# A projection-interleaved RWKV-7 decoder step: the turn's small-product visits regrouped, the output projection's two halves alternated

**Profiler page.** The page is one execution under the profiler, slowest core; times in us unless marked ns, Lnnn a source line. Parts: engine busy times, 40 slices in busy tenths (PEclk is TensorE's granted clock), DMA queues, the critical chain, the costliest instruction groups (busy, mean ns, idle before and its releaser), DMA issues. The chain is left out here.

```text
span 3109.8 us, 79318 instructions
## 1 busy us (share of the span) xinstructions
PE 2965.5 (95%) x33831; PEld 2750.2 (88%) x33831; DVE 1719.6 (55%) x2533; ACT 1071.7 (34%) x1802; POOL 402.5 (13%) x811
## 2 busy tenths in 40 slices
PE   5999999999997999999999999999999999997997
PEld 5998998988987899889899899899899898996997
DVE  4365545646545566566476575575575664665323
ACT  4332432433322234233243243243243242343332
POOL 2201001001003012012022021021021020110100
PEclk8999999999998999999999999999999999998998
DMA  3423424325333222222132122132132222222432
GB/s 103 113 69 121 127 61 149 104 55 175 92 103 98 60 68 71 57 71 66 49 82 61 52 76 71 43 85 68 47 82 54 63 71 60 68 70 79 156 89 94
DMA packets 368510, 255.32 MB, mean 82 GB/s; under 512 B 19380, under 2 KB 347568, under 8 KB 366256
## 3 DMA queue, kind: packets, MB, share of 16 engines
q1 hardware_dynamic: 342560, 184.18, 21.6%
q0 software_dynamic: 25600, 66.02, 6.7%
HBM read 212.69 MB, written 37.45 MB: 80 GB/s over the span
## 5 line engine op out<-in xcount | busy, mean ns | idle before, releaser
L204 PE MATMUL psum<-act_hi,w_hi 128*128 128x280 f32 (+2 forms) x5184 | 1585.7, 306 | 27.0 <-DVE w_lo L190 19.9
L206 PE MATMUL psum<-act_hi,w_lo 128*128 128x280 f32 (+2 forms) x5184 | 1513.8, 292 | 0.0
L205 PE MATMUL psum<-act_lo,w_hi 128*128 128x280 f32 (+2 forms) x5184 | 1512.2, 292 | 1.5 <-issue 1.5
L204 PEld LDWEIGHTS psum<-act_hi,w_hi 128*128 128x128 f32 (+1 forms) x5184 | 979.5, 189 | 91.1 <-issue 38.2
L205 PEld LDWEIGHTS psum<-act_lo,w_hi 128*128 128x128 f32 (+1 forms) x5184 | 979.3, 189 | 6.2 <-issue 2.7
L206 PEld LDWEIGHTS psum<-act_hi,w_lo 128*128 128x128 f32 (+1 forms) x5184 | 978.7, 189 | 0.0
L190 DVE TENSOR_TENSOR w_lo<-raw,w_hi 128x1024 fp32r<-128x1024 f32 (+1 forms) x324 | 396.2, 1223 | 260.9 <-ACT w_hi L182 252.1
L182 ACT CAST w_hi<-raw 128x1024 fp32r<-128x1024 f32 (+1 forms) x324 | 339.5, 1048 | 41.4 <-DMA raw<-in_w_out_dram 13.0
L1667 POOL DMA_DIRECT2D out_s_rwkv_dram<-arena x128 | 77.6, 614 | 1417.9 <-ACT arena L1815 1246.8
L2126 PE MATMUL psum<-arena 64*64 64x64 f32 x9984 | 211.2, 224 | 28.1 <-DVE arena L1954 15.2
L2126 PEld LDWEIGHTS psum<-arena 64*64 64x64 f32 x9984 | 185.3, 134 | 59.4 <-issue 59.1
(11 more groups left out here) (333 smaller groups left out, 3213.2 us busy)
## 6 DMA issues: line engine op xcount, KB each, us to landing
raw<-in_w_in_dram SPq DMA_DIRECT2D x288, 512.0 KB, 4.5
arena<-in_state_gla_dram POOLq DMA_DIRECT2D x32, 512.0 KB, 5.2
out_s_gla_dram<-arena POOLq DMA_DIRECT2D x32, 512.0 KB, 3.5
raw<-in_w_out_dram SPq DMA_DIRECT2D x32, 512.0 KB, 4.6
ob_dram<-arena POOLq DMA_DIRECT2D x16, 280.0 KB, 3.2
arena<-ob_dram POOLq DMA_DIRECT2D x16, 280.0 KB, 4.9
m_dram<-arena POOLq DMA_DIRECT2D x16, 280.0 KB, 2.6
act_lo<-m_dram SPq DMA_DIRECT2D x1, 4200.0 KB, 16.9
```

What stands on the lines that cost most here:

```text
L204: pe.matmul(out, hi, act_hi[:, k, cols], start=(k == 0), stop=False)
L205: pe.matmul(out, hi, act_lo[:, k, cols], start=False, stop=False)
L206: mm = pe.matmul(out, lo, act_hi[:, k, cols], start=False, stop=(k == KT - 1))
```

**Starting point.**

- median of 3 runs: 3108.12 us (3104.93 to 3116.43)
- the profiled execution's own time: 3111.31 us
- its span: 3109.8 us
- TensorE busy: 2965.5 us, 95%
- VectorE busy: 1719.6 us, 55%
- ScalarE busy: 1071.7 us, 34%
- mean granted TensorE clock: 0.983

**Task.**

```python
z = h @ w_in                                   # 2048 wide input, every weight tile used once
r, k, v, decay, a = ...                        # per head of 64
def step(S, inp):                              # 32 heads, RWKV-7
    sa = einsum('nhvk,nhk->nhv', S, a_t)
    S = S * w_t + sa[..., None] * b_t + v_t[..., None] * k_t
    return S, einsum('nhvk,nhk->nhv', S, r_t)
m = sigmoid(ga) * oa + sigmoid(gb) * ob
x = x + rms_norm(m @ w_out) * norm_post        # output projection, 2048 x 2048
```

**Patch.** In the turn, the sample states and the last chunk's V rows land in other banks, and the second group of grams comes before the first V transposes. One run of 7 and one of 2 steps become one run of 9, with the V, gram and A row products behind it in one visit. The last chunk's transpose of `b_k` moves ahead of `run(6)`. The inverse's first product group joins the visit that starts it, followed by `run(4)`, and the pairs (t2, x2) and (t_d, n_d) now signal apart from the product that grows the inverse: the squares signal before `run(2)`, and the growth product signals after it. VectorE's low-part splits move between these waits. In the output projection the two halves of a tile alternate from step to step over four banks, a tile is evacuated wholly before the next weights are split, and its transposes come at steps 7 and 17 of the next tile. The last tile keeps its halves one after the other.

```diff
--- before.py
+++ after.py
...
+
+            def two_halves(self, pe, t, banks, first, tokens, whole):
+
+                pe.wait_ge(self.lo.sem, self.lo.at(0, 2 * t + 2))
+                if t > 1:
+                    pe.wait_ge(self.evacuated.sem, self.evacuated.at(0, 2 * t - 2))
+                    pe.sem_inc(waited.sem, 1)
+                for n in range(2 * KT):
+                    half, k = (n // KT, n % KT) if whole else (n % 2, n // 2)
+                    cols = slice(first + half * tokens, first + (half + 1) * tokens)
+                    hi, lo = w_hi[t % 2][:, k, :], w_lo[t % 2][:, k, :]
+                    out = bank[banks[half]][:, 0:tokens]
+                    pe.matmul(out, hi, act_hi[:, k, cols], start=(k == 0), stop=False)
+                    pe.matmul(out, hi, act_lo[:, k, cols], start=False, stop=False)
+                    mm = pe.matmul(out, lo, act_hi[:, k, cols], start=False, stop=(k == KT - 1))
+                    if k == KT - 1:
+                        mm.then_inc(self.half.sem, 1)
+                    yield
...
+                    nc.scalar.copy(s8, bank[5].rearrange("p (s v) -> p s v", s=NSEQ)).then_inc(s8_ready.sem, 1)
...
-                        cs, src = (slice(4 * g, 4 * g + 4), bank[4 + g]) if g < 2 else (slice(NF, NC), bank[4][:, 0:P])
+                        cs, src = (slice(4 * g, 4 * g + 4), bank[4 + g]) if g < 2 else (slice(NF, NC), bank[3][:, P:2 * P])
+                        if g == 2:
+                            act.wait_ge(gram_read.sem, gram_read.at(i, 3))
                         nc.scalar.copy(uv[C:P, cs, :], src[C:P].rearrange("p (c k) -> p c k", k=P)).then_inc(v_read.sem, 1)
                         act.wait_ge(v_read.sem, v_read.next(i))
                     pd.split_hi(act, i, mine, 5)
...
-                    for g in range(3):
+                    for g, b, signal in ((2, 4, bk8_read), (0, 2, mine), (1, 3, bk_read)):
                         n = 8 if g < 2 else 2
-                        signal = bk_read if g == 2 else mine
-                        nc.scalar.copy(slots[:, 8 * g:8 * g + n, 0:C], bank[2 + g][:, 0:n * C].rearrange("p (s k) -> p s k", k=C)).then_inc(signal.sem, 1)
+                        nc.scalar.copy(slots[:, 8 * g:8 * g + n, 0:C], bank[b][:, 0:n * C].rearrange("p (s k) -> p s k", k=C)).then_inc(signal.sem, 1)
                         act.wait_ge(signal.sem, signal.next(i))
...
-                    for n, out in enumerate((x2, n_d, x2)):
-                        act.wait_ge(inv_mm.sem, inv_mm.at(i, n + 1))
+                    for group, out in ((1, x2), (2, n_d), (4, x2)):
+                        act.wait_ge(inv_mm.sem, inv_mm.at(i, group))
                         to_sbuf(out, 6, inv_a)
...
-                    pd.split_lo(dve, i, mine, 5)
...
+                    def grown(group):
+
+                        dve.wait_ge(inv_mm.sem, inv_mm.at(i, group))
+                        dve.tensor_copy(inv[:, 0:CROSSED], pair(2, 0, CROSSED).rearrange("p (c t) -> p c t", c=CROSSED)).then_inc(mine.sem, 1)
+                        dve.wait_ge(mine.sem, mine.next(i))
+                        tt(inv[:, CROSSED:NC], inv[:, CROSSED:NC], pair(2, CROSSED, NC - CROSSED).rearrange("p (c t) -> p c t", c=NC - CROSSED),
+                           ADD).then_inc(inv_b.sem, 1)
+                        dve.wait_ge(inv_b.sem, inv_b.next(i))
+                    dve.wait_ge(inv_mm.sem, inv_mm.at(i, 1))
+                    both(lambda c, b: dve.tensor_copy(t2[:, c, :], b(4)), inv_b)
+                    pd.split_lo(dve, i, mine, 5, halves=(0,))
+                    dve.wait_ge(inv_mm.sem, inv_mm.at(i, 2))
+                    both(lambda c, b: dve.tensor_copy(t_d[:, c, :], b(4)), inv_b)
+                    grown(3)
+                    pd.split_lo(dve, i, mine, 5, halves=(1,))
+                    grown(5)
+                    grown(6)
...
-                    if not last:
-                        pd.split_lo(dve, i, mine, 6, halves=(0,))
                     for n in range(2):
 
-                        dve.wait_ge(inv_mm.sem, inv_mm.at(i, 5 + 2 * n))
+                        dve.wait_ge(inv_mm.sem, inv_mm.at(i, 7 + 2 * n))
                         both(lambda c, b: tt(t2[:, c, :], b(6), bc(eye2, NC), ADD), inv_b)
-                        if n == 0 and not last:
-                            pd.split_lo(dve, i, mine, 6, halves=(1,))
-                        dve.wait_ge(inv_mm.sem, inv_mm.at(i, 6 + 2 * n))
+                        if not last:
+                            pd.split_lo(dve, i, mine, 6, halves=(n,))
+                        dve.wait_ge(inv_mm.sem, inv_mm.at(i, 8 + 2 * n))
                         both(lambda c, b: tt(inv[:, c, :], inv[:, c, :], b(2), ADD), inv_b)
...
-                    grams(0, range(0, 4), 2)
+                    grams(0, range(0, 4), (2, 3))
+                    grams(1, range(4, 8), (6, 7))
                     turn_v(range(0, 4), bank[4])
                     pe.wait_ge(s8_ready.sem, s8_ready.at(i, 1))
                     pe.sem_inc(waited.sem, 1)
-                    grams(1, range(4, 8), 6)
                     turn_v(range(4, 8), bank[5])
-                    run(7)
+                    run(9)
                     pe.wait_ge(gram_read.sem, gram_read.at(i, 1))
                     pe.sem_inc(waited.sem, 1)
-                    grams(2, range(NF, NC), 2)
-                    pe.wait_ge(v_read.sem, v_read.at(i, 1))
-                    pe.sem_inc(waited.sem, 1)
-                    turn_v(range(NF, NC), bank[4])
-                    run(2)
-                    pe.wait_ge(v_read.sem, v_read.at(i, 3))
+                    turn_v(range(NF, NC), bank[3][:, P:2 * P])
+                    grams(2, range(NF, NC), (2, 3))
+                    pe.wait_ge(v_read.sem, v_read.at(i, 2))
                     pe.sem_inc(waited.sem, 1)
...
                     run(3)
                     pe.wait_ge(gram_read.sem, gram_read.at(i, 3))
                     pe.sem_inc(waited.sem, 1)
+                    pe.wait_ge(v_read.sem, v_read.at(i, 3))
+                    pe.sem_inc(waited.sem, 1)
                     for c in CHUNK_ORDER:
                         for h in range(2):
                             m = mm(pair(2, c, 1)[half_of(c, h, 1)], gram[C:P, c, h, 0:C],
                                    uv[C:P, c, 64 * h:64 * h + 64], start=True, stop=True)
                     m.then_inc(from_v_done.sem, 1)
+                    pe.wait_ge(af_read.sem, af_read.at(i, 1))
+                    pe.sem_inc(waited.sem, 1)
+                    tr(bank[4][:, 0:P], b_k[:, NF, :], ident[:, :])
                     run(6)
 
                     pe.wait_ge(af_read.sem, af_read.at(i, 2))
                     pe.sem_inc(waited.sem, 1)
-                    for c in range(NC):
+                    for c in range(NF):
                         m = tr(bank[2 + c // 4][:, c % 4 * P:(c % 4 + 1) * P], b_k[:, c, :], ident[:, :])
                     m.then_inc(bk_turned.sem, 1)
                     pe.wait_ge(inv_ready.sem, inv_ready.at(i, 1))
                     pe.sem_inc(waited.sem, 1)
                     each(6, of(t_d), of(n_d), crossed=(1, 0))
-                    run(2)
+                    pe.wait_ge(bk8_read.sem, bk8_read.at(i, 1))
+                    pe.sem_inc(waited.sem, 1)
+                    pe.wait_ge(af_ready.sem, af_ready.at(i, 1))
+                    pe.sem_inc(waited.sem, 1)
+                    each(4, of(n_d), of(t_d), inv_mm, crossed=(1, 0))
+                    run(4)
+                    pe.wait_ge(inv_a.sem, inv_a.at(i, 1))
+                    pe.sem_inc(waited.sem, 1)
+                    pe.wait_ge(inv_b.sem, inv_b.at(i, 1))
+                    pe.sem_inc(waited.sem, 1)
                     pe.wait_ge(bk_read.sem, bk_read.at(i, 1))
                     pe.sem_inc(waited.sem, 1)
-                    pe.wait_ge(af_ready.sem, af_ready.at(i, 1))
-                    pe.sem_inc(waited.sem, 1)
-                    each(4, of(n_d), of(t_d), inv_mm, crossed=(1, 0))
-                    run(3)
-                    pe.wait_ge(inv_a.sem, inv_a.at(i, 1))
-                    pe.sem_inc(waited.sem, 1)
-                    pe.wait_ge(inv_b.sem, inv_b.at(i, 1))
-                    pe.sem_inc(waited.sem, 1)
                     each(6, of(t2), of(x2), crossed=(0, 1))
-                    each(4, of(x2), of(t2), crossed=(0, 1))
+                    each(4, of(x2), of(t2), inv_mm, crossed=(0, 1))
                     run(2)
                     each(2, of(t2), of(inv), inv_mm, crossed=(0, 1), keep=True)
                     run(2)
                     pe.wait_ge(inv_a.sem, inv_a.at(i, 2))
                     pe.sem_inc(waited.sem, 1)
+                    pe.wait_ge(inv_b.sem, inv_b.at(i, 2))
+                    pe.sem_inc(waited.sem, 1)
+                    each(6, of(n_d), of(t_d), inv_mm, crossed=(1, 0))
                     pe.wait_ge(inv_b.sem, inv_b.at(i, 3))
                     pe.sem_inc(waited.sem, 1)
```

(71 more changed lines are left out.)

**Outcome.** New time over old: 0.986, so faster.

| | before | changed |
|---|---|---|
| median | 3112.27 us | 3066.15 us (3064.66 to 3068.71, 4 runs) |
| ratio | | 0.986 (0.9835 to 0.9886) |
| profiled execution, its span | 3111.31, 3109.8 us | 3064.66, 3063.1 us |
| TensorE busy | 2965.5 us | 2952.1 us |
| TensorE idle (span less busy) | 144.3 us | 111.0 us |

The account below looks back on a forecast made before the run. The prediction took TensorE, busy for 95% of the span, to bound the kernel. Its terms, 15 + 8 + 2 + 7 - 3 = 29 us, gave about 3079 us, range 3067 to 3095.

Parts of the forecast that it names:

- The third visit, forecast 15 us: In 14 of 16 turns TensorE waits about 1.1 us for VectorE's grown inverse; the whole 15.2 us was to go.
- Two visits fewer in a turn, forecast 8 us: Entering, leaving and the small products' own start cost 0.25 us a visit; 32 visits fewer were to save 8 us.
- Gaps called "issue", forecast 2 us: Of TensorE's 10.6 us of issue gaps, some, say 2 us, were to go with the visits saved.
- The output projection, forecast 7 us: 5.0 us wait behind late weights goes, about 2 us from slower steps behind it, 1.5 from alternating halves; net 7 us.
- where the forecast had 1.5: Output projection: the late weights were to hold the next tile for about 1.5 us.
- where I had said 1.5: Output projection, first tile: alternating halves halve the pace at which it asks for low parts, worth 1.5 us.
- ScalarE's later copies, forecast 3 us lost: In each turn the split and A row copy come about 1.5 us later; 0.2 us a turn allowed, 3 us.
- The strongest way to a slower kernel: The ScalarE chain overruns by 2.5 us in every turn, 40 us in all, giving about 3116 us.

**Why the mechanism held and the gain was larger.**

**The main cause.** The kernel became 46 us faster (3112.27 to 3066.15 us) mainly because TensorE, which does the same 33831 matmuls, stopped waiting for short operations of VectorE and ScalarE at four places in each of 16 turns, 25 of the 46 us: 14 at one place, as two runs show, and 11 at the three others, by the lengths of the stretches in the two traces. At each of the four the visit starts a fixed 0.15 or 0.30 us after the end of one such operation, in at least 14 of the 16 turns. The output projection gave 6.0 us, fewer visits 5.6 (by the traces), the order of the grams 4.6; differences between runs are good to about 3 us. The largest place is the wait until VectorE had copied the squares and grown the inverse: signalling the squares ahead of the product that grows the inverse was worth 13.9 us when it was done alone on the kernel before, and 13.7 us when it was undone alone in the changed one. The order of VectorE's work is a condition of the rest: with its weight splits put back ahead of the copies the changed kernel took 3093.99 us, 27.8 us more. One of the waits that came back, for the copy of t2, is 1.24 us a turn there and was 0.17 before the change, when two more steps stood ahead of the products that it copies. Those 27.8 us are not a part of the gain that adds to the others.

**The third visit, forecast 15 us: held.** The forecast took the wait for the grown inverse, 15.2 us in 14 turns, to go whole. The growth product signalled apart from the squares was worth 13.9 us when it was done alone and 13.7 us when it was undone alone. The trace gives 16.4 us net for this stretch, in which the wait of 1.13 us a turn went and gaps of 0.3 us a turn appeared in the next visit. The wait stood in 14 turns of 16, as forecast: in the other two a pause of 1.8 us inside the two steps, for which the program has no reason, hid the wait.

**Two visits fewer in a turn, forecast 8 us (0.25 us for each of 32): the price was low, and the gain was lower still, because the merged visits have costs of their own.** Pulling two pairs of products apart in each turn, without a new wait, cost 11.2 us, 0.35 us a visit. But the two merges of the change left only about 0.35 us a turn in the traces, once the waits and the order of the grams are taken out (0.48 - 0.34 in the first visits, 0.70 - 0.49 further on), some 5.6 us in all. The second merged visit takes 1.48 us for its 72 products, where 72 take 1.31 elsewhere: its second half waits for ScalarE's copy of the last chunk's `b_k`, and starts 0.30 us after that copy ends in 14 of 16 turns. In the first, products of 64x64 now follow the grams of 64x128 without steps between, and the first of them still starts 0.20 us after the last gram.

**Gaps called "issue", forecast 2 us: this step failed.** I took 10.6 us of "issue" in 37 gaps as overhead of issuing. 32 of them stand at the same two places of every turn, 0.23 us ahead of the second product group of the inverse and 0.16 us ahead of the first Newton update, and both are waits: ScalarE's third copy of `b_k` ended 0.30 us before the visit, and the VectorE addition that makes t2 for the Newton round ended 0.30 us before it and stood behind half a weight split. A third, for VectorE's copy of t2 behind a whole weight split, had no row at all. By the length of the step stretches the three cost 0.32, 0.22 and 0.17 us a turn, 11 us in all, and none of them is left in the changed kernel. That the splits cause such waits was run: with them put back the Newton wait returned at 0.23 us a turn. The 5 us behind ScalarE's third copy rest on the traces alone. The list of waits shows less than the cost because a matmul's busy time overlaps the next one: steps start every 0.13 us and are shown 0.29 us long, so a gap under about 0.16 us vanishes and a longer one is shown that much shorter. From 1003 us on, 1827 us of the kernel before hold 24,922 matmuls and 1,795.6 us busy, and 1,787 us of the changed one hold 24,939 and 1,781.6: 14 us of the gain sat in "busy". By the Trainium skill, Perfetto Trace Analysis, section "Tensor Engine Instruction (MATMUL, LD_WEIGHTS)", the end of a matmul is estimated from its size and not observed; the 14 us agree with that.

**The order of the grams, not forecast.** The forecast has no term for the swap of grams and V transposes, which I had read as neutral. Put back alone it cost 4.6 us by the time of the kernel and 5.4 by the trace: the first visit grew from 3.39 to 3.73 us, 0.17 us for each of the two changes of form that it adds between products over 64 rows and transposes over 128. The Trainium skill, TensorEngine Tiling (Array Packing), section "Key Properties", says that changing the tiling mode drains TensorE; this visit, with its 0.17 us a change, agrees.

**The output projection, forecast 7 us: 6.0 us.** With it put back alone the kernel took 6.0 us more. The wait of 5.0 us behind late weights went, and with it a slow stretch behind it: there, after TensorE had stood still, the granted clock was 0.50 for 5.5 us (1.2 of 2.4 GHz) and step matmuls started every 0.23 us instead of 0.13, while it is 1.00 in these tiles of the changed kernel. 1.9 + 0.4 us of waits came back one tile later, where the forecast had 1.5. The first tile gained 0.5 us where I had said 1.5. Alternating halves did nothing to the pace: a tile takes 12.64 us either way.

**ScalarE's later copies, forecast 3 us lost: nothing.** TensorE was to wait 0.2 us a turn for the copies of the A rows, which come later now. The three steps ahead of the V product take 1.36 us, the V product 1.28 and the six steps behind it 2.40 in every turn (1.35, 1.20 and 2.43 before), with no gap for the later copies; 0.09 of the 1.28 is the transpose that moved there. The strongest way to a slower kernel, that this chain overruns, did not happen.

Together: 29 us forecast, 46 measured (42 from the 3108.12 us that the forecast started from), and 3066.15 us lies just below the low end of the range, 3067. The 17 us are the short waits (11.4 instead of 2), the grams (4.6), the ScalarE allowance (3) and, against these, the third visit, the merged visits and the output projection (4.5 less together). About 4.5 us are left: pauses inside visits, 4.4 us fewer in the growth of the inverse and the Newton rounds by the trace. Over all turns the pauses of over 0.2 us make 10.8 us in the kernel before, 7.9 in the changed one and 3.7 to 13.0 in those of the experiments, one execution each. As they vary that much between kernels, they are not counted as a gain of the change. Of the 27.8 us with the splits put back some 5 are pauses.

**What the pauses are.** By the traces TensorE is waiting for its own instructions there. Each of the 105 pauses of over 0.2 us inside a group of inverse products, in the traces of the eight kernels, stands at the same place, within one instruction, of a block of 256 in TensorE's recorded stream (a matmul counts as two, its weight load and itself). One DMA queue carries instructions in packets of 16,384 bytes, in the kernel before 275 of them for 69,318 recorded TensorE instructions, or 271 blocks of 256:

```profile
q8 instruction: 275, 4.51, 0.6%
```

Such a packet started 2.2 to 2.9 us before the end of the pause in 104 of the 105. 256 instructions are 128 matmuls, about 2.3 us of small products at 0.018 us each but 16 us of steps at 0.13, so it is in and right behind dense visits that TensorE runs out of instructions. One pause stands after the same 23 products of the same turn in the changed kernel and in four of the experiments. No run varied this on purpose; with the squares and the growth product signalled together again, so that TensorE waited 1.1 us in each turn, the pauses fell from 7.9 to 3.7 us.

**What to carry to other kernels.**

On an engine that is nearly always busy, compare the length of equal stretches of work (here two steps, 0.97 us against 1.27 and 2.11), not the list of waits: it names a short wait "issue" or not at all. A gap that recurs at the same place in every turn was here a semaphore, and one that comes in some turns only, inside a group without a wait, was the stream of instructions. When work is packed closer on one engine, reorder the helpers' queues with it, the copy that someone waits for first and the weight split after it; here that order decided 28 us. And count a switch between kinds of matmul as work of its own.

**What the runs showed of the hardware.**

- One interruption of a stream of 128-row steps by 64 x 64 products costs 0.35 us by the time of the kernel (11.2 us for 32); by the trace 0.15 of it is the second start of the small products (1.46 less 1.31) and 0.19 the steps' side (1.93 less 1.74).
- A change between 64-row products and 128-row transposes costs 0.17 us by the trace, 0.14 by the time of the kernel (4.6 us for 32), although nothing depends on the order.
- Between the end of the operation that a visit waits for and the visit's first product lie 0.15 us where its semaphore is the last that TensorE waits for there (three places in two kernels), and 0.30 us where one more semaphore, already fulfilled, is waited for behind it (four places in three kernels). No run swapped two such waits; by these rows the one that is fulfilled last belongs last.
- TensorE pauses inside groups of small products without a wait in the program, for up to 0.94 us in the changed kernel and up to 2.6 us in another, from one product's start to the next. All these pauses stand at one place of a block of 256 of its recorded instructions, 2.2 to 2.9 us after the start of a packet on the instruction queue (104 of 105). The pauses of over 0.2 us in the turns summed to between 3.7 and 13.0 us from kernel to kernel, which makes a difference of 2 or 3 us between kernels no evidence on a single wait.
